# Streaming encoder step on 8 cores: window loads on a second queue, blocks contiguous in DRAM, lists reordered

## The diff under test

All 8 loads of the window are issued from ScalarE's queue, at the head of ScalarE's list, and SyncE keeps the weights and the rest. The weights and the window lie in DRAM block by block instead of partition by partition. The order of the calls is changed on every engine, and two uses of a PSUM bank change places. The parts at the start and at the end of the lists, and the layout:

```diff
@@ sync
             def load_weights(g, ks):
-                    sp.dma_start(raw, w_d[g][:, k, :]).then_inc(loaded, 16)
+                    sp.dma_start(raw, w_d[g][k, :, :]).then_inc(loaded, 16)
...
-            def load_window(i):
-                sp.dma_start(xo[:, i, :], xo_d[:, i, :]).then_inc(xo_in[i], 16)
...
+            load_weights(0, range(0, 1))
             load_constants(0, N_FIRST, first_in)
-            load_window(0)
-            load_weights(0, range(0, 1))
-            load_window(1)
-            load_weights(0, range(1, 3))
-            load_window(2)
...
+            load_weights(0, range(1, 8))
+            load_weights(1, range(0, 5))
...
+            load_weights(5, range(2, 3))
+            store_cache()
+            store_keys()
+            load_weights(5, range(4, 5))
+            store_values()
+            load_weights(5, range(3, 4))
             load_weights(5, range(5, 6))
...
-            store_cache()
-            load_weights(6, range(1, 4))
-            load_weights(6, range(5, 6))
+            load_weights(6, range(3, 4))
+            load_weights(6, range(2, 3))
+            load_weights(6, range(4, 6))
             load_weights(6, range(7, 8))
-            load_weights(6, range(4, 5))
+            store_conv()
+            load_weights(7, range(0, 1))
             load_weights(6, range(6, 7))
-            load_weights(7, range(1, 3))
-            store_keys()
-            load_weights(7, range(0, 1))
+            load_weights(7, range(4, 5))
             load_weights(7, range(3, 4))
-            store_values()
-            store_conv()
-            load_weights(7, range(4, 7))
+            load_weights(7, range(1, 2))
             load_residual(0)
-            load_weights(7, range(7, 8))
+            load_weights(7, range(2, 3))
+            load_weights(7, range(5, 8))
@@ scalar
+            def load_window(i):
+                act.dma_start(xo[:, i, :], xo_d[i, :, :]).then_inc(xo_in[i], 16)
...
+            load_window(0)
+            load_window(1)
+            load_window(2)
+            load_window(3)
             set_up_act()
+            load_window(4)
+            load_window(5)
+            load_window(6)
+            load_window(7)
+            split_weights(0, range(0, 1))
             split_window(0)
-            split_weights(0, range(0, 1))
             window_squares(0)
...
-            o_square(1)
-            exp_scores(4)
-            split_weights(7, range(0, 1))
-            o_square(2)
+            split_y(1)
+            split_y(2)
+            split_weights(7, range(0, 2))
             tanh_gate(7)
-            split_weights(7, range(1, 3))
             take_pT(3)
...
-            split_weights(7, range(5, 8))
+            split_weights(7, range(2, 8))
@@ tensor
-            weigh_values(0)
...
             k_ends()
+            weigh_values(0)
             own_item("gate", 7)
-            scores(4)
-            probs_T(2)
             state_update(0)
             gla_o(0)
+            probs_T(2)
+            scores(4)
...
@@ host
-        w = np.concatenate([src[:, a:a + n] for a, n in parts], 1).reshape(KT, P, WIDTHS[g]).transpose(1, 0, 2)
+        w = np.concatenate([src[:, a:a + n] for a, n in parts], 1).reshape(KT, P, WIDTHS[g])
...
-        w_d.append(dram("w_" + name, (P, KT, WIDTHS[g]), "ExternalInput"))
-    xo_d, xp_d = dram("window", (P, KT, ALL), "ExternalInput"), dram("earlier", (PRE, P, KT, P), "ExternalInput")
+        w_d.append(dram("w_" + name, (KT, P, WIDTHS[g]), "ExternalInput"))
+    xo_d, xp_d = dram("window", (KT, P, ALL), "ExternalInput"), dram("earlier", (PRE, P, KT, P), "ExternalInput")
```

More of the change, by code:

```diff
@@ L83 @@
 BATCHES = PRE // BATCH
-USES = [(u[:-1], int(u[-1])) if u[:3] not in ("pre", "out") else (u[:3], int(u[3:])) for u in ("akv0 akv1 akv2 akv3 gq0 pre0 pre1 pre2 pre3 gk0 gv0 gv1 pre4 gv2 pre5 pre6 pre7 pre8 pre9 aq0 aq1 "
+USES = [(u[:-1], int(u[-1])) if u[:3] not in ("pre", "out") else (u[:3], int(u[3:])) for u in ("akv0 akv1 akv2 akv3 gq0 pre0 pre1 pre2 pre3 gk0 gv0 gv1 gv2 pre4 pre5 pre6 pre7 pre8 pre9 aq0 aq1 "
               "aq2 qs0 aq3 qs1 pre10 pre11 pre12 pre13 qs2 qs3 gate0 kT0 cT0 cT1 kS0 gate1 gate2 gate3 cnT0 cnT1 "
@@ L459, in load_residual @@
                 sp.wait_ge(used, USE["gate", 7] + 1)
-                sp.dma_start(xres[:, ks, :], xo_d[:, ks, HALO:HALO + Q]).then_inc(xres_in[i], 16)
+                sp.dma_start(xres[:, ks, :], xo_d[ks, :, HALO:HALO + Q].rearrange("k p n -> p k n")).then_inc(xres_in[i], 16)
+            load_weights(0, range(0, 1))
             load_constants(0, N_FIRST, first_in)
-            load_window(0)
-            load_weights(0, range(0, 1))
-            load_window(1)
-            load_weights(0, range(1, 3))
-            load_window(2)
[L468 to L479, removed]
+            load_weights(0, range(1, 8))
+            load_weights(1, range(0, 5))
             load_constants(N_FIRST, N_NEXT, next_in)
-            load_weights(1, range(5, 7))
+            load_weights(1, range(5, 6))
             load_key_weights(0)
+            load_weights(1, range(6, 8))
+            load_weights(2, range(0, 1))
             load_key_weights(1)
-            load_weights(1, range(7, 8))
+            load_frames(0)
+            load_frames(1)
+            load_weights(2, range(3, 4))
             load_weights(2, range(1, 2))
-            load_weights(2, range(0, 1))
-            load_frames(0)
+            load_weights(2, range(4, 5))
             load_weights(2, range(2, 3))
             load_tile(0)
-            load_weights(2, range(4, 5))
-            load_frames(1)
-            load_weights(2, range(3, 4))
             load_tile(1)
             load_tile(2)
-            load_weights(2, range(5, 6))
             load_tile(3)
-            load_weights(2, range(6, 7))
+            load_weights(2, range(7, 8))
+            load_weights(2, range(5, 7))
             load_frames(2)
-            load_weights(2, range(7, 8))
             load_frames(3)
@@ L502, in _ @@
             load_frames(5)
-            load_weights(3, range(3, 4))
[L504 to L511, removed]
+            load_tile(4)
+            load_tile(5)
+            load_tile(6)
+            load_weights(3, range(1, 3))
+            load_weights(3, range(0, 1))
+            load_tile(7)
+            load_weights(3, range(3, 4))
             load_tile(8)
             load_tile(9)
+            load_weights(3, range(4, 5))
             load_frames(6)
@@ L518, in _ @@
             load_frames(9)
+            load_weights(4, range(3, 4))
+            load_weights(4, range(0, 2))
             load_tile(10)
+            load_weights(4, range(4, 5))
             load_tile(11)
-            load_weights(4, range(0, 1))
-            load_weights(4, range(3, 4))
+            load_weights(4, range(2, 3))
             load_tile(12)
-            load_weights(4, range(2, 3))
+            load_frames(10)
             load_tile(13)
-            load_weights(4, range(1, 2))
-            load_weights(4, range(4, 5))
-            load_frames(10)
             load_frames(11)
@@ L531, in _ @@
             load_frames(13)
+            load_weights(4, range(7, 8))
             load_weights(4, range(5, 7))
+            load_constants(N_NEXT, N_CONST, later_in)
+            load_weights(5, range(1, 2))
             load_weights(5, range(0, 1))
[L534 to L537, removed]
+            load_weights(5, range(2, 3))
[4 more added lines that the diff above has]
+            load_weights(5, range(3, 4))
             load_weights(5, range(5, 6))
@@ L563, in _ @@
             store(sp, 3)
+            load_residual(1)
             store(sp, 4)
@@ L633, in _ @@
             tile_rinv(3)
+            k_rms()
             tile_rinv(4)
@@ L652, in _ @@
             zero(6)
+            ln_rms(0)
             ln_rms(1)
@@ L905, in _ @@
             split_weights(0, range(6, 8))
-            split_weights(1, range(0, 2))
+            split_weights(1, range(0, 3))
             window_squares(2)
-            split_weights(1, range(2, 4))
+            split_weights(1, range(3, 5))
             split_window(7)
-            split_weights(1, range(4, 5))
             window_squares(3)
@@ L915, in _ @@
             take_item("akv", 1)
+            take_item("akv", 2)
             take_norms()
-            split_weights(2, range(0, 2))
-            take_item("akv", 2)
             mean_square(0)
+            split_weights(2, range(0, 4))
+            take_item("akv", 3)
+            split_weights(2, range(4, 5))
             mean_square(1)
-            take_item("akv", 3)
-            split_weights(2, range(2, 5))
             glu_tanh(0)
             glu_tanh(1)
+            take_tile(0)
             table("natural_log_exp_and_others")
-            take_tile(0)
             take_tile(1)
-            split_weights(2, range(5, 6))
+            first_taps()
             take_lowrank(0)
-            first_taps()
-            split_weights(2, range(6, 7))
```

(251 more changed lines are left out.)

31 lines of the change are left out of this document (13 added, 18 removed).

## What the kernel has to compute

```python
def mixer_layer(x, ...):
    h = rmsnorm(x, norm_g)
    proj = h @ w_in                                   # 1024 x 2832
    aq, ak, av, ag, gq, gk, gv, gg, glr, cv, cgl, cg = jnp.split(proj, offsets, axis=-1)
    # sliding-window attention with sinks, 8 query heads on 2 key heads, band of 192
    y_attn = band_attention(rmsnorm(aq), [k_hist, rmsnorm(ak)], [v_hist, av], sinks, q_pos0) * silu(ag)
    # gated linear attention, chunks of 64, a running state per head
    log_a = log_sigmoid(glr @ gla_w_up + gla_b) / 16
    o, s_fin = gla_chunked(gq * GLA_DK ** -0.5, gk, gv, log_a, gla_s0)
    y_gla = rmsnorm(o, gla_g) * silu(gg)
    # causal depthwise convolution of width 31 over a gated input, then a pointwise product
    u = cv * sigmoid(cgl)
    c = depthwise_conv([conv_hist, u], conv_w) + conv_b
    y_conv = (silu(layernorm(c)) @ w_pw + b_pw) * silu(cg)
    y = concat([y_attn, y_gla, y_conv]) @ w_out       # 1024 x 1024
    return x + y, new_k, new_v, s_fin, new_conv
```

## Where the time went without the edit

| what | value |
|---|---|
| time, median of 3 runs | 213.22 us (213.06 to 238.04) |
| the profiled execution, its time and span | 215.26 us, 213.3 us |
| spans of cores 0 to 7 | 213.3, 211.0, 209.4, 211.0, 210.1, 208.1, 210.9, 212.3 us |
| TensorE, matmuls busy | 200.7 us (94%) |
| VectorE busy | 156.0 us (73%) |
| ScalarE busy | 117.4 us (55%) |
| DMA | 37.46 MB, mean 176 GB/s |

### One profiled run, no edit

How to read it: one execution, slowest core, us unless ns; L and a number is a source line. 1 busy time by engine, 2 the same in 40 slices (tenths; PEclk the granted TensorE clock), 3 DMA queues, 4 the chain that set the end, 5 groups by cost and what they waited for, 6 DMA issues and landing times.

```text
span 213.3 us, 4045 instructions; the slowest of 8 cores (208.1 to 213.3 us)
## 1 busy us (share of the span) xinstructions
PE 200.7 (94%) x1450; PEld 176.2 (83%) x1450; DVE 156.0 (73%) x391; ACT 117.4 (55%) x265; POOL 26.8 (13%) x54
## 2 busy tenths in 40 slices
PE   8599999999999999999999998999999985799994
PEld 8489999999998499977796747998888863599993
DVE  0287964786869995789927798799999996767311
ACT  2597835777827068642987505697978438321000
POOL 3000002202200032100461005400000031000000
PEclk9999999999999999999999999999999998899999
DMA  5999799999995789954599700056270571062072
GB/s 92 264 288 294 187 269 305 290 244 294 211 356 181 224 206 281 346 209 133 141 274 257 228 13 3 0 151 154 58 194 4 137 134 28 0 168 92 6 206 101
DMA packets 18884, 37.46 MB, mean 176 GB/s; under 512 B 2992, under 2 KB 8752, under 8 KB 18736
## 3 DMA queue, kind: packets, MB, share of 16 engines
q1 hardware_dynamic: 18864, 37.20, 62.3%
HBM read 35.72 MB, written 1.47 MB: 174 GB/s over the span
## 4 chain that ended last, share of the span: by engine, by line
PE 76%; DVE 10%; DMA 7%; ACT 3%; issue 2%; SPq 1%; ACTq 0%; DVEq 0%
PE J L1678 14%; PE J L1724 13%; PE S L1767 11%; PE J L2005 8%; PE J L1690 6%; PE T L1701 5%; PE J L1712 4%; DMA wraw<-w_out 4%; DMA xo<-window 3%; PE S L2005 3%; DVE wl L1065 2%; PE J L1912 2%; PE S L1788 1%; PE S L1701 1%; PE T L1745 1%
## 5 line engine op out<-in xcount | busy, mean ns | idle before, releaser
L1678 PE MATMUL J<-xh,wh 128*128 128x264 f32 (+1 forms) x112 | 34.0, 304 | 0.1
L1678 PE MATMUL J<-xh,wl 128*128 128x264 f32 (+1 forms) x112 | 32.4, 289 | 0.0
L1678 PE MATMUL J<-xl,wh 128*128 128x264 f32 (+1 forms) x112 | 32.2, 288 | 0.0
L1065 DVE SCALAR_TENSOR_TENSOR wl<-wraw,const,wh 128x512 fp32r<-128x512 f32 (+2 forms) x40 | 26.5, 696 | 6.7 <-ACT wh L676 6.7
L676 ACT ACTIVATE wh<-wraw,const 128x512 fp32r<-128x512 f32 (+2 forms) x40 | 25.4, 673 | 10.1 <-PE J L1678 3.7
L1724 PE MATMUL J<-wk,xp 128*128 128x144 f32 x224 | 28.8, 286 | 0.0
L1724 PEld LDWEIGHTS J<-wk,xp 128*128 128x128 f32 x224 | 28.1, 190 | 0.2
L1182 DVE SCALAR_TENSOR_TENSOR acc<-u,cwh,acc 128x294 f32<-128x294 f32 x60 | 27.3, 519 | 0.1
L1767 PE MATMUL S<-xr,kt 128*128 128x512 f32 x56 | 24.9, 593 | 0.0
L1678 PEld LDWEIGHTS J<-xh,wh 128*128 128x128 f32 x112 | 21.1, 189 | 1.2 <-DVE wl L1065 0.6
L1678 PEld LDWEIGHTS J<-xh,wl 128*128 128x128 f32 x112 | 21.1, 189 | 0.4 <-issue 0.2
(11 more groups left out here) (290 smaller groups left out, 469.4 us busy)
## 6 DMA issues: line engine op xcount, KB each, us to landing
xr<-earlier_rows SPq DMA_DIRECT2D x14, 512.0 KB, 5.8
xp<-earlier SPq DMA_DIRECT2D x14, 512.0 KB, 8.6
wraw<-w_out SPq DMA_DIRECT2D x16, 256.0 KB, 3.9
first_raw<-w_conv SPq DMA_DIRECT2D x8, 256.0 KB, 7.7
wraw<-w_q SPq DMA_DIRECT2D x8, 256.0 KB, 8.5
wraw<-w_ag SPq DMA_DIRECT2D x8, 256.0 KB, 7.8
wraw<-w_gates SPq DMA_DIRECT2D x8, 256.0 KB, 3.7
xo<-window SPq DMA_DIRECT2D x8, 243.0 KB, 7.2
```

Source lines behind the costliest of these rows:

```text
L1065: dve.scalar_tensor_tensor(lo, src, gain[:, k:k + 1], f(hi), ALU.mult, ALU.subtract).then_inc(w_lo, 1)
L1678: last = pe.matmul(bank[0:n, 0:xb - xa], w, x[:, k, xa:xb], start=(k == 0 and m == 0), stop=(k == KT - 1 and m == 2))
```

## A guess before measuring

The matrix engine was taken to bound the kernel, leaving only its late start and few holes to win: 213.2 - 2 (start) - 2.5 (late stage) = 208.7, said as 208.8 us, range 206.0 to 212.3.

## Measured

The kernel now needs 1.3% more time.

The kernel became slower: 216.36 us (215.83 to 235.76, 5 runs) against 213.78 us (213.06 to 238.04, 5 runs) for the kernel before, a ratio of 1.0126 with a 95% interval of 1.0081 to 1.017. The profiled execution took 216.25 us. Ratios leave disturbed executions out, while the medians beside them still contain some; so where a median and a ratio disagree, the ratio is the one to read.

A forecast was written before the change was run, and what follows sets the result against it.

The forecast's parts named there:

- the start: Start of the kernel: two queues issue window and weights side by side, first window block first; 1.5 to 2.5 us won.
- The half about the transfers: Start of the kernel: window and weights issued side by side, first window block out first; no size of its own.
- The half about ScalarE: Start of the kernel: ScalarE spends issue time on eight loads before its first split; named as a counterweight, without a size.
- 12.30 us for the start of the steady products: Start of the kernel: steady products begin at 12.30 us, after TensorE waits 2.6 us there.
- The way to the other side: Eight loads hold ScalarE's first splits, new orders open holes that lower the clock: 216 us; slower by over 2%, chance 0.06.
- The late stage: Around the output weights: moving small stores earlier and last splits behind the normed outputs' work gives back 2 to 4 us.
- The sum: Whole kernel: 213.2 less 2 for the start and 2.5 for the late stage gives 208.7, say 208.8 us.
- The layout: How blocks lie in DRAM: named as part of the change, given no gain of its own in the forecast.
- TensorE is full from 14 to 130 us: Middle of the kernel: TensorE has no room there, so the rest of the reordering counts as zero on average.

## Looking back

### Why the prediction was wrong

**The measured outcome.** I forecast 208.8 us (206.0 to 212.3), faster by over 2% at even odds; the kernel took 216.36 us, 1.26% slower than before. The main cause is the start. ScalarE's list has four window loads behind its wait for the first constants and ahead of its first split: on the slowest core the constants land at 7.0 us, four issues take 2.59 us, and the first split starts at 9.73, although its weight block has been there since 6.5. The first product comes at 10.1 to 12.1 us instead of 8.1 to 10.3. That this is the cause is shown both ways: with this start alone put into the kernel before, the time rose to 216.84 us (ratio 1.0162), and with the four loads moved behind the first splits in the changed kernel it fell to 212.38 us (0.9949).

**The step that failed: the start, where two queues that issue side by side were to win 1.5 to 2.5 us and ScalarE's issue time stood at nothing.** It was 2.3 us lost at the first product (median of the cores 8.8 us before, 11.1 after). The half about the transfers came true: weight block 0 landed 1.4 us earlier (5.2 us instead of 6.6, median of the cores) and window block 1 0.9 us earlier (6.7 instead of 7.6). The half about ScalarE failed. I set its issue time against the gain in one clause without a price, although the trace of the kernel before had one, 0.41 to 1.93 us for one window load on SyncE; two of its rows, core 0:

```profile
1.19 0.42 SPq L422 DMA_DIRECT2D xo<-window  x1
3.55 1.67 SPq L422 DMA_DIRECT2D xo<-window  x1
```

And I read the list of calls without the waits inside them: the set-up call hides a wait for the first constants, and with 256 KB of weights issued ahead of these 4 KB, and window loads beside them, they landed at 5.2 us on the core least hit and 7.0 on the slowest, where it had been 2.4 to 2.6 on all. I also took 12.30 us for the start of the steady products; on that core they began at 9.87, with one gap of 0.37 us up to 12.30. The way to the other side that I named (loads on ScalarE hold its first splits, holes in which the clock falls, 216 us) is what happened; I held it to be 6% likely for over 2% and did not put it into the sum. Only its mechanism was off: the fifth load did not wait for transfers ahead of it to drain, since with all eight ahead of that wait they went out in one piece of 4.50 to 5.35 us, and the time was 212.83 us (0.9955). Even with this start mended the second queue gains nothing that can be told from the noise: with the four loads behind the splits the ratio to the kernel before was 0.9949 (0.993 to 0.9968), with the window loads given back to SyncE 0.993 (0.989 to 0.997).

The Trainium skill, DMA: Bandwidth & Descriptors, section "Issuing engines are not separate DMA queues", states that transfers started by several engines end up on the same 16 DMA engines, and that a second issuing engine saves only the time of initiating them. The trace agrees: window block 1 was issued 0.95 us earlier and landed 0.9 us earlier (medians of the cores), while window block 0, issued 0.45 us earlier, landed no sooner (5.4 us against 5.3). The issue time that SyncE saved came at ScalarE's cost.

**The term that was missing: the clock.** On core 7, the slowest, TensorE stood for 5.17 us after its warm-up products, and its next ones ran at half rate (a start every 0.27 us against 0.15). From first product to end that core needed 202.4 us where three cores with a clock of 1.00 needed 200.0. Core 6 needed 202.8; its clock fell at the start and once more late (0.91 between 186 and 200 us). With the loads behind the splits the first product came at 7.1 to 9.8 us, and no core needed more than 201.6 us from there to its end.

**The late stage: right that a wait would go, wrong in what it is worth.** I forecast that moving the small stores away from the output weights, and the last splits behind the work on the normed outputs, gives back 2 to 4 us. The 2.4 us wait before the pointwise product shrank to 0.2. With the stores moved alone in the kernel before, that wait vanished on every core too, but the time stayed (ratio 0.9994, 0.9957 to 1.0031): the slow transfer moved along (8.44 us on the slowest core, right behind the stores of the convolution state), and other waits came in its place. That the small stores slow the blocks beside them fits these rows and is not shown. The time of the kernel is set by whichever core is unluckiest: core 0 lost 2.4 us there, while core 3 idled for 1.3 us between 14 and 60 us.

**The sum mixed two executions.** I took the losses of core 0 from a profiled execution of 215.26 us and subtracted them from a median of 213.22 us, in which the slowest core had lost about 2 us less to begin with. Even with the start mended the changed kernel takes 212.4 us, not 208.8.

**The layout, which I valued at nothing, was the best part of the change.** I named it only as a move of blocks in DRAM. Alone in the kernel before it gave 211.90 us (ratio 0.986, 0.9795 to 0.9926): between 14 and 35 us a core moved 269.3 instead of 250.6 GB/s, with as many packets and bytes over the whole kernel as before, and TensorE's holes there nearly vanished. "TensorE is full from 14 to 130 us" was true of cores 0 and 7; core 3 of the same profile was busy for 20.20 us of 21.00 between 14 and 35 us. The Trainium skill, DMA: Bandwidth & Descriptors, section "Latency and other measured facts", reports lower rates for copies whose row pitch is a large power of two, 512 KiB to 8 MiB, and advises to pad the pitch or to lay tiles out contiguously. This run agrees with the advice at much smaller pitches, 12 to 16 KiB (8 blocks of 384 to 512 floats); whether the pitch or the contiguity did it was not tried.

**What stays open.** The start costs 1.62% alone and the layout gives 1.40%, so 0.2% would be left; measured are 1.26%. The rest, about 1%, would fall to the new order of the lists or to the parts acting together. With the start taken back but the new lists and the new layout kept, the ratio was 0.993 (0.989 to 0.997), with the layout alone 0.986 (0.9795 to 0.9926). The two intervals overlap and come from different sets of runs, so a cost of the new lists is possible but not shown. In the first of these kernels TensorE idled for 2.76 us between 165 and 186 us on all cores, and three of them (2, 4 and 6) show a granted clock of 0.92 or 0.93 there; with the layout alone it idled for 2.39 us on six cores and the clock was 1.00 on all. But five cores with the longer idle time kept their clock of 1.00 too, and they needed 199.8 to 200.2 us from first product to end, as with the layout alone (198.9 to 200.3). So the only loss that these rows show with the new lists is the late clock on three cores, and the longer idle time alone does not decide it. Not tried either was to issue the first constants ahead of the first weight block: in the changed kernel they landed 0.5 to 1.6 us behind it.

### What to carry to other kernels

A load that is issued from a compute engine costs that engine its place in the list: put it ahead of every wait in which the engine would stand idle anyway, or behind the first work that others wait for, and read the waits inside each call, not the calls. Where all cores run the same program and the slowest one counts, look at the holes of every core, not at those of the profiled slowest, and subtract losses only from the execution that had them. Test a change of layout by itself: it may be worth more than the order of the work.

### What the runs showed of the hardware

- A 4 KB load that is first in the queue landed after 1.7 to 1.9 us; issued second, behind a block of 256 KB and beside a queue that sends window blocks, it took 4.0 us on core 0 and 5.8 us on core 7.
- Issues on ScalarE's queue took 0.46 us each at 0.73 us (four in 1.86 us) and 0.65 us each at 7.10 us (four in 2.59 us), while SyncE issued too; eight in a row took 4.50 to 5.35 us.
- Between 14 and 35 us a core moved 269.3 GB/s with blocks that lie contiguously in DRAM, and 250.6 GB/s with blocks that had a pitch of 12 to 16 KiB between rows, with 18884 packets in both, while the median time from issue to landing of the first weights stayed at 7.7 us on the slowest core.
